# Weight slots of 1024 columns, filled at most two behind a tile, in a two-block float32 network on one core

**Trace summary.** How to read it: one execution, slowest core, us unless ns; L and a number is a source line. 1 busy time by engine, 2 the same in 40 slices (tenths; PEclk the granted TensorE clock), 3 DMA queues, 4 the chain that set the end, 5 groups by cost and what they waited for, 6 DMA issues and landing times.

```text
span 1740.5 us, 17953 instructions
## 1 busy us (share of the span) xinstructions
PE 1625.6 (93%) x7282; PEld 1260.0 (72%) x7282; DVE 744.9 (43%) x1248; ACT 637.3 (37%) x1166; POOL 142.8 (8%) x75
## 2 busy tenths in 40 slices
PE   3999997888999999999999997898999899999998
PEld 2786775754446887888888886776667788888886
DVE  3234432234444445432323235567854433334443
ACT  6223331134545335422222124524464432222322
POOL 1001111000002111001011000010000101001000
PEclk9998997888999999999999999898999899999999
DMA  4222222100001224222323222221101312223221
GB/s 165 64 73 97 72 98 101 49 24 25 13 1 49 97 86 146 73 90 92 109 85 109 73 96 97 73 98 49 49 25 49 133 37 85 85 91 110 91 75 70
DMA packets 38370, 135.01 MB, mean 78 GB/s; under 512 B 5120, under 2 KB 5504, under 8 KB 38032
## 3 DMA queue, kind: packets, MB, share of 16 engines
q1 hardware_dynamic: 38288, 133.88, 22.4%
HBM read 131.76 MB, written 2.10 MB: 77 GB/s over the span
## 4 chain that ended last, share of the span: by engine, by line
PE 86%; DVE 6%; ACT 5%; DMA 1%; issue 1%; POOL 0%; SPq 0%; DVEq 0%; ACTq 0%
PE bank L1080 15%; PE bank L1081 15%; PE bank L1082 15%; PE bank L1117 9%; PE bank L1119 9%; PE bank L1118 9%; PE bank L1290 2%; PE bank L1271 2%; DVE w_lo L1777 2%; ACT w_hi L1370 2%; PE bank L1342 1%; PE bank L1281 1%; PE bank L1329 1%; DVE h_lo L1839 1%; PE bank L1360 1%
## 5 line engine op out<-in xcount | busy, mean ns | idle before, releaser
L1080 PE MATMUL bank<-h_hi,w_hi 128*128 128x512 f32 (+1 forms) x984 | 401.8, 408 | 1.5 <-DVE h_lo L1839 0.8
L1081 PE MATMUL bank<-h_hi,w_lo 128*128 128x512 f32 (+1 forms) x984 | 396.8, 403 | 0.0
L1082 PE MATMUL bank<-h_lo,w_hi 128*128 128x512 f32 (+1 forms) x984 | 395.9, 402 | 0.0
L1777 DVE TENSOR_TENSOR w_lo<-w_raw,w_hi 128x1024 fp32r<-128x1024 f32 (+2 forms) x183 | 245.5, 1365 | 311.7 <-ACT w_hi L1370 311.6
L1370 ACT ACTIVATE w_hi<-w_raw 128x1024 fp32r<-128x1024 f32 (+3 forms) x229 | 225.8, 1025 | 296.0 <-PE bank L1119 187.2
L1080 PEld LDWEIGHTS bank<-h_hi,w_hi 128*128 128x128 f32 (+1 forms) x984 | 189.4, 192 | 54.1 <-issue 5.6
L1082 PEld LDWEIGHTS bank<-h_lo,w_hi 128*128 128x128 f32 (+1 forms) x984 | 188.4, 192 | 47.6 <-issue 0.8
L1081 PEld LDWEIGHTS bank<-h_hi,w_lo 128*128 128x128 f32 (+1 forms) x984 | 188.9, 192 | 45.4 <-issue 0.8
L2257 POOL TENSOR_TENSOR w_lo<-w_raw,w_hi 128x1024 fp32r<-128x1024 f32 (+2 forms) x46 | 110.6, 2405 | 1352.7 <-ACT w_hi L1370 1352.7
L1117 PE MATMUL bank<-w_hi,f_hi 128*128 128x512 f32 x432 | 172.0, 398 | 0.0
L1119 PE MATMUL bank<-w_lo,f_hi 128*128 128x512 f32 x432 | 170.6, 395 | 0.0
(11 more groups left out here) (240 smaller groups left out, 1981.1 us busy)
## 6 DMA issues: line engine op xcount, KB each, us to landing
w_raw<-in_wstream SPq DMA_DIRECT2D x226, 512.0 KB, 3.9
x<-in_x SPq DMA_DIRECT2D x4, 512.0 KB, 7.4
w_k<-in_w_k SPq DMA_DIRECT2D x1, 2048.0 KB, 11.3
w_v<-in_w_v SPq DMA_DIRECT2D x1, 2048.0 KB, 9.0
x<-in_x SPq DMA_DIRECT2D x1, 2048.0 KB, 8.3
w_raw<-in_wstream SPq DMA_DIRECT2D x8, 256.0 KB, 2.6
out<-acc SPq DMA_DIRECT2D x8, 256.0 KB, 2.0
con<-in_constants SPq DMA_DIRECT2D x1, 777.0 KB, 4.5
```

The source lines that it names most:

```text
L1080: self.nc.tensor.matmul(o, hi[:, j, cols], in_hi[:, j, :], start=(j == 0), stop=False)
L1081: self.nc.tensor.matmul(o, lo[:, j, cols], in_hi[:, j, :], start=False, stop=False)
L1082: done = self.nc.tensor.matmul(o, hi[:, j, cols], in_lo[:, j, :], start=False, stop=(j == nk - 1))
L1777: return self.nc.vector.tensor_tensor(out, a, b, op)
```

**Starting point.**

| what | value |
|---|---|
| time, median of 3 (lowest to highest) | 1743.17 us (1739.91 to 1746.14) |
| profiled execution, its own time | 1742.49 us |
| its span in the trace | 1740.5 us |
| TensorE matmul busy | 1625.6 us, 93% |
| VectorE, ScalarE, GpSimd busy | 744.9 us, 637.3 us, 142.8 us |
| cuts on ScalarE, `w_hi` (x229) | 225.8 us, 1025 ns each |
| cuts on VectorE, `w_lo` (x183) | 245.5 us, 1365 ns each |
| cuts on GpSimd, `w_lo` (x46) | 110.6 us, 2405 ns each |
| loads of 512 KB into `w_raw` (x226) | 3.9 us to landing |
| mean granted TensorE clock | 0.962 |
| share of the chain that ended last | TensorE 86%, VectorE 6%, ScalarE 5%, DMA 1% |

**Reference program.**

```python
def first_block(x, ...):                       # x: (1, 512, 1024), float32
    h = rms_norm(x, norm_mix_pre)
    proj = h @ w_in                            # split into q, k, v, r, a, ..., two merge gates
    o_gla = gla_mixer(g_q, g_k, g_v, g_r, g_a, ...)    # 4 heads, chunks of 64
    o_nsa = nsa_mixer(n_q, n_kc, n_vc, ...)            # 8 heads in 2 groups
    mixed = sigmoid(merge_gla) * (o_gla @ w_proj_gla) + sigmoid(merge_nsa) * (o_nsa @ w_proj_nsa)
    x = x + rms_norm(mixed @ w_out, norm_mix_post)
    h = rms_norm(x, norm_ffn_pre)
    f = (silu(h @ w_ffn_gate) * (h @ w_ffn_up)) @ w_ffn_down      # 1024 -> 2816 -> 1024
    return x + rms_norm(f, norm_ffn_post)

def _layer(x, ...):                            # the second block
    h = rmsnorm(x, g_attn)
    p = h @ w_in_2                             # two convolution branches, q, k, v of 8 heads
    x = x + concatenate([y_a, y_b, y_c]) @ w_out_2
    h2 = rmsnorm(x, g_ffn)
    return x + square(relu(h2 @ w_ff1)) @ w_ff2        # 1024 -> 4096 -> 1024
# then a last rmsnorm with g_final_2
```

**Change tried.** The four slots of 2048 columns become eight of 1024, so that a chunk, a slot and a raw piece are the same thing, and a tile waits for whole chunks. The order of the chunks is no longer written down by hand but recorded by running the order of the tiles once. `bring` is called after every tile and adds at most two cuts there (`PACE`), where before it added all that were free after the last tile of a slot; only at the start are up to eight added at once, now behind the first norm. The calls in `turn_behind` (up to three cuts between `residual` and `turn`) and after the first two rows of the two output layers go away. The places take as many bytes as before.

```diff
-BETWEEN = 3
+PACE = 2
...
-CH = 2048
-HALF = CH // 2
+CH = 1024
...
     def by_column(layer, w, c, nk=KD):
-
-        n = CH // nk
-        for a in range(0, len(c), n):
-            out.append((layer, w, 0, nk, c[a:a + n]))
+        here = CH // nk
+        for a in range(0, len(c), here):
+            out[layer].append((layer, w, 0, nk, c[a:a + here]))
 
     def by_row(layer, w, c, row0, nk):
-
-        for a in range(0, nk, 4):
-            out.append((layer, w, row0 + a * P, min(4, nk - a), c))
+        here = CH // len(c)
+        for a in range(0, nk, here):
+            out[layer].append((layer, w, row0 + a * P, min(here, nk - a), c))
...
-NW, NRAW = 4, 3
-CHUNKS = plan()
-FIRST_PART, PARTS = [], []
-
-
-def list_parts():
-    at = 0
-    for n, (_, _, _, nk, c) in enumerate(CHUNKS):
-        size = nk * len(c)
-        FIRST_PART.append(len(PARTS))
-        PARTS.extend((n, a, min(size, a + HALF), at) for a in range(0, size, HALF))
-        at += P * size
...
+NW, NRAW = 8, 3
...
-    def bring(self, most=len(PARTS)):
-        end = min(len(PARTS), self.split + most)
+    def bring(self, most):
+
+        end = min(len(CHUNKS), self.split + most)
         while self.split < end:
-            p = self.split
-            n = PARTS[p][0]
+            n = self.split
             if n in GUESTS:
                 if GUESTS[n][0] not in self.guests:
                     return
             elif n in BEFORE and BEFORE[n] not in self.freed:
                 return
             self.split += 1
-            self.split_part(p, *PARTS[p][:3], self.freed.get(BEFORE.get(n)))
+            self.split_chunk(n, SIZES[n], self.freed.get(BEFORE.get(n)))
...
                 if w == here - 1:
                     self.freed[n] = t
-                    self.bring()
+                self.bring(PACE)
                 f += 1
                 yield
...
             if last:
                 self.freed[n] = t
-                self.bring()
+            self.bring(PACE)
...
             if n not in held:
-                held[n] = [self.next_chunk(layer) for _ in range((nk + 3) // 4)]
+                held[n] = [self.next_chunk(layer)]
+                while sum(CHUNKS[c][3] for c in held[n]) < nk:
+                    held[n].append(self.next_chunk(layer))
...
             if i == TT - 1:
                 for c in held[n]:
                     self.freed[c] = t
-                if not tile_by_tile or n == halves[-1]:
-                    self.bring()
+            self.bring(PACE)
             yield
...
         if i == TT - 1:
             self.residual(stage, i, t)
-            self.bring(BETWEEN)
             self.turn(stage, i - 1)
             self.scale(stage, i, t)
...
-        self.bring()
+        self.bring(NW)
         self.gla_phase()
...
     def ow_out(self, n, i, t):
         if n == 1:
             self.turn_behind(1, i, t)
-            if i < 2:
-                self.bring(2)
...
     def ow2_out(self, n, i, t):
         if n == 1:
             self.turn_behind(3, i, t)
-            if i < 2:
-                self.bring(2)
+
+
+class Listing(Order):
+
+
+    def __init__(self):
+        super().__init__(None)
+        self.layers = catalogue()
+
+    def next_chunk(self, layer):
+        CHUNKS.append(self.layers[layer].pop(0))
+        return len(CHUNKS) - 1
...
-    def split_part(self, p, *_):
-        if p + NRAW < len(PARTS):
-
-            self.wait_ge("w_lo_pool" if ON_POOL[p] else "w_lo_dve", LO_COUNT[p])
-            self.part(p + NRAW)
+    def first_load(self, n):
+        at = P * sum(SIZES[:n])
+        source = self.k.wstream[at:at + P * SIZES[n]].rearrange("(p n) -> p n", p=P)
+        self.load(f"raw_load{n % NRAW}", self.k.w_raw[:, n % NRAW, 0:SIZES[n]], source)
+
+    def split_chunk(self, n, *_):
+        if n + NRAW < len(CHUNKS):
+
+            self.wait_ge("w_lo_pool" if ON_POOL[n] else "w_lo_dve", LO_COUNT[n])
+            self.first_load(n + NRAW)
...
-    def part_ready(self, n, j):
-
-        p = FIRST_PART[n] + j * len(CHUNKS[n][4]) // HALF
-        self.wait_ge("w_lo_pool" if ON_POOL[p] else "w_lo_dve", LO_COUNT[p])
+    def chunk_ready(self, n):
+        self.wait_ge("w_lo_pool" if ON_POOL[n] else "w_lo_dve", LO_COUNT[n])
```

More of the change, by code:

```diff
@@ L2 @@
+from collections import defaultdict
 from contextlib import ExitStack
@@ L80, with catalogue @@
 FFN2_GROUPS = groups_of(D_FF2 // P, [6, 6, 5, 5, 5, 5])
-def plan():
-    out = []
+def catalogue():
+    out = defaultdict(list)
     def by_column(layer, w, c, nk=KD):
-        n = CH // nk
-        for a in range(0, len(c), n):
-            out.append((layer, w, 0, nk, c[a:a + n]))
+        here = CH // nk
+        for a in range(0, len(c), here):
+            out[layer].append((layer, w, 0, nk, c[a:a + here]))
     def by_row(layer, w, c, row0, nk):
-        for a in range(0, nk, 4):
-            out.append((layer, w, row0 + a * P, min(4, nk - a), c))
+        here = CH // len(c)
+        for a in range(0, nk, here):
+            out[layer].append((layer, w, row0 + a * P, min(here, nk - a), c))
@@ L98, in plan @@
     o = OFF1
-    by_column("gla a", "w_in", cols(o["ga"], 16))
+    by_column("gla a", "w_in", cols(o["ga"], RANK))
     for n in range(2):
         by_row("gla v", "w_in", cols(o["gv"] + 512 * n, 512), 0, KD)
[L103 to L110, removed]
+    for h in range(GLA_H):
+        by_column("gla qk", "w_in", cols(o["gq"] + DK * h, DK) + cols(o["gk"] + DK * h, DK))
@@ L111, in plan @@
     by_row("nsa v gate", "w_in", cols(o["vs"], P) + cols(o["vw"], P) + cols(o["gate"], 24), 0, KD)
-    gla_qk(1)
     by_column("nsa kc vc", "w_in", cols(o["kc"], P) + cols(o["vc"], P))
[L114 to L118, removed]
-    by_column("nsa ks kw", "w_in", cols(o["ks"], P) + cols(o["kw"], P))
-    by_column("gla r", "w_in", cols(o["gr"] + D - 2 * P, 2 * P))
@@ L121, in plan @@
[L121 to L127, removed]
+    by_column("gla r", "w_in", cols(o["gr"], D))
+    by_column("nsa ks kw", "w_in", cols(o["ks"], P) + cols(o["kw"], P))
+    for j in range(REP):
+        by_column("nsa q", "w_in", cols(o["nq"] + DH * j, DH) + cols(o["nq"] + DH * (REP + j), DH))
@@ L128, in plan @@
+    by_column("merge gates", "w_in", cols(o["mg"], D) + cols(o["mn"], D))
+    by_column("proj gla", "w_proj_gla", cols(0, D))
+    by_column("proj nsa", "w_proj_nsa", cols(0, D), 4)
     for n in range(2):
         by_row("out", "w_out", cols(512 * n, 512), 0, KD)
[L131 to L148, removed]
@@ L150, in plan @@
-    ffn(1, FFN1_GROUPS, ["w_ffn_gate", "w_ffn_up"], "w_ffn_down")
+    for f in range(D_FF // P):
+        by_column("up 1", "w_ffn_gate", cols(P * f, P))
+        by_column("up 1", "w_ffn_up", cols(P * f, P))
+    for t0, nt in FFN1_GROUPS:
+        for n in range(2):
+            by_row("down 1", "w_ffn_down", cols(512 * n, 512), P * t0, nt)
     o = OFF2
@@ L153, in plan @@
     by_row("v 2", "w_in_2", cols(o["v"], 512), 0, KD)
-    def qk2(f):
+    for f in range(4):
         by_column("qk 2", "w_in_2", cols(o["q"] + P * f, P) + cols(o["k"] + P * f, P))
-    for f in range(3):
-        qk2(f)
     by_column("ac ah 2", "w_in_2", cols(o["ac"], 512))
-    qk2(3)
     by_column("ab 2", "w_in_2", cols(o["ab"], 256))
@@ L164, in plan @@
         by_row("out 2", "w_out_2", cols(512 * n, 512), 0, KD)
-    ffn(2, FFN2_GROUPS, ["w_ff1_2"], "w_ff2_2")
-    return out
+    by_column("up 2", "w_ff1_2", cols(0, D_FF2))
+    for t0, nt in FFN2_GROUPS:
+        for n in range(2):
+            by_row("down 2", "w_ff2_2", cols(512 * n, 512), P * t0, nt)
+    return out
+CHUNKS = []
+def plan():
+    return CHUNKS
 _vec = [("norm_mix_pre", 8), ("norm_ffn_pre", 8), ("g_attn_2", 8), ("g_ffn_2", 8), ("gla_b_alpha", 4),
@@ L299, in place_all @@
             place(n, at + 512 * i, [P], F32R) for i, n in enumerate(("ident_r", "upper_r", "ones_r", "block_r")))
-        self.w_raw = place("w_raw", self.end, [NRAW, HALF])
+        self.w_raw = place("w_raw", self.end, [NRAW, CH])
         self.w_hi = place("w_hi", self.end, [NW, CH], F32R)
@@ L368, in place_all @@
         spare = [4 * S * f for f in (6, 8, 10, 4)]
-        self.guest_hi = [place(f"guest_hi{m}", f_hi + at, [HALF], F32R) for m, at in enumerate(spare)]
-        self.guest_lo = [place(f"guest_lo{m}", f_lo + at, [HALF], F32R) for m, at in enumerate(spare)]
+        self.guest_hi = [place(f"guest_hi{m}", f_hi + at, [CH], F32R) for m, at in enumerate(spare)]
+        self.guest_lo = [place(f"guest_lo{m}", f_lo + at, [CH], F32R) for m, at in enumerate(spare)]
         self.cat = place("cat", at, [KD, S])
@@ L434, in __init__ @@
     def __init__(self, k, queue=None):
-        self.k, self.nc, self.queue, self.covered = k, k.nc, queue, {}
+        self.k, self.nc, self.queue, self.covered = k, k and k.nc, queue, {}
         self.used = self.t = self.split = 0
@@ L553, in run @@
         self.setup()
-        for p in range(NRAW):
-            self.first_load(p)
+        for n in range(NRAW):
+            self.first_load(n)
```

(46 more changed lines are left out.)

**Effect.** Run time stayed within half a per cent, up by 0.19%.

| what | before | after |
|---|---|---|
| time, median (lowest to highest) | 1743.74 us (1739.91 to 1747.95) | 1747.77 us (1742.93 to 1751.93) |
| ratio to before, 95% interval | | 1.0019 (1.0011 to 1.0026) |
| span in the trace | 1740.5 us | 1746.2 us |
| matmul busy | 1625.6 us | 1636.1 us |
| idle TensorE (span less busy) | 114.9 us | 110.1 us |

The kernel became 0.19% slower, where 1722 us, a gain of about 21 us, was forecast. TensorE is idle for 4.8 us less than before, but the same 7282 matmuls keep it busy for 10.5 us more.

The account below looks back on a forecast made before the run. TensorE was taken to bound the kernel, busy 1625.6 of 1740.5 us. Gains of 11 (chain loads), 3 (start), 2 and 4 us made 20, with 1 or 2 of clock about 21: 1722 us, range 1705 to 1739.

Parts of the forecast that it names:

- The same amount of cutting is left in the attention phases, spread more finely: Attention phases: the amount of cutting stays the same, only spread more finely; counted as nothing.
- the strongest way to the other side: Cutting falls behind or precedes every short attention step; ten new waits of one cut pair (1.0 + 1.4 us) give 1750 us.
- Second failed term: the start: Start of the kernel: two VectorE cuts (2.36 us) and the ScalarE cut before them go behind the norm, about 3 us gained.
- at most two behind a tile find their load landed: Whole kernel: with at most two cuts behind a tile and three raw buffers, cuts should find their load landed.
- The three waits for a raw load in the chain: Cuts in the chain behind loads not yet landed: 3.65, 4.27 and 4.94 us, 12.9 us together, counted as 11 us gained.
- the cuts behind the second-last down projection: Two of the four cuts at once behind that projection fall away from the chain, about 2 us gained.
- those in the norms: Cuts between residual and turn of the three later norms, about 4 us gained together.
- 1 or 2 us of clock: In 1050 to 1120 us, clock 0.88 with 15.7 us idle: less idle time may give back 1 or 2 us more.
- the third load: Third raw load in the chain, 4.94 us: TensorE saw less of it, its wait for h_lo being 6.5 us at most.

**Why the prediction was wrong.**

**The main cause.** The kernel became 0.19% slower (1747.77 to 1743.74 us) because in the first attention stage a weight cut (the splitting of a loaded weight piece into its high and low part) now stands right behind each of eight merge-gate tiles that are strewn among the attention steps, not behind every second. With that alone put back (cuts behind every second gate tile) the kernel after took 1733.2 us; with that alone put into the kernel before it went from 1743.18 to 1759.88 us, 16.7 us slower. The stage took 190.0 us before and 209.1 us after. A cut is shared by ScalarE, which waits for the tile's end and evacuates it, and VectorE, which waits for ScalarE; the softmax steps behind the cut in VectorE's program wait too. That the place is the cause is shown; this path through VectorE is shown only in part, since in the kernel before with single cuts its wait for ScalarE's half grew only from 33.6 to 36.5 us, while ScalarE's wait for VectorE's softmax statistics grew from 37.7 to 45.9 us. With the same number of single cuts four attention steps later, VectorE's wait for them fell from 44.0 to 11.9 us and the stage to 194.3 us, in a kernel of 1737.37 us. A second, separate loss stands at the start of the kernel; either one alone taken out of the kernel after makes it faster than before.

**Most of the loss is clock, not idle time.** Of the 19.1 us, TensorE's own idle time makes 2.9 us. The other 16.2 us are the same 632 matmuls at a lower mean clock, 0.82 in place of 0.89, about 75 us of the stage at 1.2 GHz in place of 42. No single wait there is longer than 4.8 us in either kernel; there are short ones throughout. The Trainium skill, page "TensorE: Matmul & The Clock Gate", section "A second HAM failure mode: psum-queue depth-cycling", tells of a bf16 kernel whose frequent short idle times between groups of matmuls make the clock swing between its two levels. The trace of this float32 kernel agrees: 28.6 us of idle time, in pieces of at most 4.3 us for the largest group of waits, and a clock that falls nine times in the stage (seven before).

**Where the forecast failed: "The same amount of cutting is left in the attention phases, spread more finely, for which I count nothing."** The amount was the same and the places were not. The forecast named "a cut in front of every short attention step" only as the strongest way to the other side, and priced it by the cuts' own 2.4 us; the own time is not what costs. That this gave 1750 us, near the measured 1747.77, is luck: ten such waits on top of its 1722 us are 1746 us, and in the trace the stage loses 2.9 us to idle time and 16.2 us to the clock.

**Second failed term: the start.** The forecast had it gain 3 us, since two cuts leave the path of the first norm. The last norm of the start did come 2.3 us earlier (scaling at 28.28 us, before at 30.60). But all eight cuts now stand in one row behind it, with three raw buffers: from the fourth on each waits for a load that can only be issued after an earlier cut. SyncE's program is in order as well, so the small load of the gate weights `w_alpha` was issued at 48.6 us (43.4 before), and TensorE waited 5.7 us for it. The Trainium skill, page "DMA: Bandwidth & Descriptors", section "Anatomy of one DMA — SWDGE (gpsimd) path", says that the DMA engines do not wait on semaphores, and that such a wait is spent on the sequencer that issues. The trace agrees, with SyncE standing in waits for cuts until 48.3 us. By the first matmul of the next stage the delay was 8.4 us. With three cuts at the start in place of eight the kernel took 1735.63 us, and TensorE was 7.4 us earlier at its last down projection. The argument that at most two behind a tile find their load landed held: over the whole kernel, ScalarE's idle time in front of its cuts that ended with a raw load fell from 47.4 to 13.1 us. The one place where the change adds eight at once was not put through it.

**What was right.** The three waits for a raw load in the chain (3.65, 4.27 and 4.94 us) are gone from their places, and the waits of TensorE on norms and transpositions shrank: 13.3 to 10.1 us in the third norm, 6.5 to 1.2 us in front of the wide layer of the second block. From the end of the first attention to the last matmul the kernel after gains 14.6 us (13.1 to 15.2 us in the other traces with the new slots), and 7.2 us between the start and that attention (in those others 0.5 to 5.9 us, so that part is less sure). Together that is 21.8 us; the forecast for these parts was 18 us, its 21 less the 3 for the start. What its smaller terms brought one by one (2 us for the cuts behind the second-last down projection, 4 us for those in the norms, 1 or 2 us of clock) no run shows. One of its reasons does not hold: it had TensorE see less than the 4.94 us of the third load because its wait there was 6.5 us at most, which is more; that wait fell by 5.3 us. With both losses taken out, three cuts at the start and pairs behind the gate tiles, the kernel took 1723.46 us, 17.4 us less than the kernel before beside it (1740.87 us).

**The sum.** 8.4 and 19.1 us lost, 7.2 and 14.6 us won: 5.7 us, the difference of the two spans. The forecast was off by 26.7 us of that measure: 19.1 us for the attention stage that it put at nothing, 11.4 us for the start (3 us won forecast, 8.4 us lost), less 3.8 us won beyond the forecast elsewhere.

**What to carry to other kernels.**

In a stage of short dependent steps, count the places at which a piece of background work ties two engines to the end of a long tile, not the background work's own time; put it some steps behind the tile, or in fewer places. Where a change replaces bursts by a steady pace, look for the one burst that it leaves or makes (here the start), and count it against the number of buffers and against what stands behind it in the queue of the engine that issues loads. In the sum of a forecast, price a wait in such a stage at more than its own length where the rows already show a clock below 1 there.

**What the runs showed of the hardware.**

2.9 us more idle time in a stage of 190 us came with 33 us more at the lower clock and 16.2 us more matmul time, more than five times the idle time. And with single cuts four steps later TensorE idled less than in the kernel before (22.2 against 25.7 us) at a lower mean clock (0.85 against 0.89). So the sum of idle time does not tell the granted clock of such a stage. How the waits are spread is the likely rest, but no run varied that by itself.

Two of these kernels, the kernel after and the one with its cuts behind every second gate tile, have the same program up to the first gate tile, which comes after the attention has begun; their first attention began at 337.0 and at 344.4 us. A shift of 7 us between two single traces is thus no evidence by itself. The stage lengths are: 206.0 to 209.1 us in three traces with a single cut behind each gate tile, 190.0 to 193.3 us in three with pairs behind every second.
